# Delta stage of a two-block network kernel: key transfers through ACT's DMA queue, problems begun five steps ahead

### What does this kernel compute?

```python
def gated_delta_rule(...):
    ...
    def step(s, xs):
        qc, kc, vc, gc, bc = xs
        qc = jnp.repeat(qc, DN_GROUP, axis=1)
        kc = jnp.repeat(kc, DN_GROUP, axis=1)
        gcum = jnp.cumsum(gc, axis=-1)
        decay = jnp.exp(jnp.where(tri, gcum[..., :, None] - gcum[..., None, :], -jnp.inf))
        kk = jnp.einsum('bhid,bhjd->bhij', kc, kc)
        m = jnp.where(strict, bc[..., :, None] * kk * decay, 0.0)
        rhs = jnp.concatenate([vc * bc[..., None], kc * (bc * jnp.exp(gcum))[..., None]], axis=-1)
        sol = lax.linalg.triangular_solve(eye + m, rhs, left_side=True, lower=True, unit_diagonal=True)
        u, w = sol[..., :DN_HEAD_V], sol[..., DN_HEAD_V:]
        v_new = u - jnp.einsum('bhid,bhdv->bhiv', w, s)
        a_qk = jnp.einsum('bhid,bhjd->bhij', qc, kc) * decay
        o = (jnp.einsum('bhid,bhdv->bhiv', qc * jnp.exp(gcum)[..., None], s)
             + jnp.einsum('bhij,bhjv->bhiv', a_qk, v_new))
        tail = jnp.exp(gcum[..., -1:] - gcum)
        s = (s * jnp.exp(gcum[..., -1])[..., None, None]
             + jnp.einsum('bhjd,bhjv->bhdv', kc * tail[..., None], v_new))
        return s, o
```

### Which lines change?

`LEAD` goes from 4 to 5: `n = s + 5`. The work for the inverses of problems 2m and 2m + 1 moves from step 2m - 2 to the end of step 2m - 3, and their round trip through `inv_d` is put in SP's program of the step after. `keys_d` is written and read by ACT's queue: written at the end of the step in which the keys are made, read back in the next step. There are two buffers for the blocks, six for the decays and for the transposed keys. On PE and DVE the key work is spread over the step. The key matrix of the next problem now waits until both matrices of the one before have been written (`32 * x`). The diff, cut (indices `% 5` and `% 4` that only become `% 6` are left out):

```diff
-LEAD = 4
+LEAD = 5
...
+        self.AT.append([area(14336 + 512 * d, 512) for d in range(2)])
...
-        self.M = [silu_w[:, 0:512], silu_w[:, 512:1024], c2[:, 1024:1536], c2[:, 1536:2048]]
+        self.M = [silu_w[:, 0:512], silu_w[:, 512:1024], c2[:, 1024:1536], c2[:, 1536:2048],
+                  area(15360, 512), area(15872, 512)]
...
-        self.inv, self.inv_turned, self.half = blk[:, 0:256], vec[:, VEC["b_ada0"]:VEC["b_ada0"] + 256], blk[:, 256:320]
+        first = VEC["b_ada0"]
+        self.inv = [blk[:, 0:256], vec[:, first:first + 256]]
+        self.inv_turned, self.half = vec[:, first + 256:first + 512], blk[:, 256:320]
...
             if c is not None and c > 0:
                 self.pe_state_keys(pe, s, 1)
-            if n is not None:
-                self.pe_keys(pe, n, 0)
             if a is not None:
                 self.pe_turn(pe, a, 4)
             if c is not None:
                 self.pe_key_turn(pe, s)
             if n is not None:
-                self.pe_keys(pe, n, 1)
+                self.pe_keys(pe, n, 0)
             if a is not None:
                 self.pe_right(pe, a, 4)
             if c is not None:
...
                 self.pe_left(pe, a, 5)
             if c is not None and c > 0:
                 self.pe_queries(pe, s, 0)
-            if n is not None:
-                self.pe_turn_keys(pe, n)
             if a is not None:
                 self.pe_turn(pe, a, 5)
             if c is not None and c > 0:
                 self.pe_queries(pe, s, 1)
+            if n is not None:
+                self.pe_keys(pe, n, 1)
             if a is not None:
                 self.pe_right(pe, a, 5)
             if c is not None:
...
                 self.pe_turn(pe, a, 6)
             if c is not None and c < 3:
                 self.pe_state_next(pe, s, 0)
+            if n is not None:
+                self.pe_turn_keys(pe, n)
             if a is not None:
                 self.pe_right(pe, a, 6)
             if c is not None and c < 3:
...
-        def keys_out(x, lane, tile):
-            dst = bass.AP(tensor=keys_d.tensor, offset=(2 * x + lane) * 4 * KEYS_PITCH,
-                          ap=[[128, 128], [KEYS_PITCH, 4], [1, 128]])
-            sp.dma_start(dst, self.heads(tile)).then_inc(T["keys_out"], 16)
-
-        def own_blocks(x, lane):
-            src = bass.AP(tensor=keys_d.tensor, offset=(2 * x + lane) * 4 * KEYS_PITCH,
-                          ap=[[BASE * 128 + BASE, 32], [128, BASE], [1, BASE]])
-            at = 64 * lane + 32 * (x % 2)
-            dst = self.inv[at:at + 32, :].rearrange("p (r i) -> p r i", r=BASE)
-            sp.dma_start(dst, src).then_inc(T["blocks"], 16)
+                sp.dma_start(self.AT[x % 6][d], row_of(sums, x, d)).then_inc(T[f"rows{x % 3}"], 16)
...
-        for x in range(5):
+        for x in range(LEAD):
+            if x >= 3:
+                sp.wait_ge(T[f"rows{x % 3}"], 32)
             sum_rows(x)
-        for s in range(-LEAD, DELTA_STEPS):
-            n = self.problem(s + LEAD)
-            if s > 0:
+        for s in range(1 - LEAD, DELTA_STEPS):
+            n, m = self.problem(s + LEAD), self.batch(s - 1)
+            if s >= 0 and n is not None:
+                if s == 0:
+                    sp.wait_ge(T["v_copied"], DN_HEADS)
+                for d in range(2):
+                    if s > 0:
+                        sp.wait_ge(T[f"op{d}"], s)
+                sp.wait_ge(T[f"rows{n % 3}"], 32 * (n // 3))
+                sum_rows(n)
+            if s > 0 and s % 4 > 0:
                 for d in range(2):
                     sp.wait_ge(T[f"op{d}"], s)
-                if n is not None:
-                    sum_rows(n)
-                if s % 4 > 0:
-                    for d in range(2):
-                        sp.dma_start(self.QE[d], row_of(rows, s, d)).then_inc(T["qd"], 16)
-            m = self.batch(s)
+                    sp.dma_start(self.QE[d], row_of(rows, s, d)).then_inc(T["qd"], 16)
             if m is not None:
                 sp.wait_ge(T["inv"], m + 1)
-                for lane, tile in enumerate((self.inv, self.inv_turned)):
+                for lane, tile in enumerate((self.inv[m % 2], self.inv_turned)):
                     dst = bass.AP(tensor=inv_d.tensor, offset=(128 * m + 32 * lane) * 256, ap=[[64 * 256, 2], [256, 32], [1, 256]])
                     sp.dma_start(dst, tile[64 * lane:64 * lane + 64, :]).then_inc(T["inv_out"], 16)
                 sp.wait_ge(T["inv_out"], 32 * (m + 1))
...
                     if x > 1:
                         sp.wait_ge(T["id"], x - 1)
                     src = bass.AP(tensor=inv_d.tensor, offset=(128 * m + 64 * (x % 2)) * 256, ap=[[BASE, 128], [8 * 256, 8], [1, BASE]])
-                    if x % 2:
+                    if x > 0:
                         sp.wait_ge(T["inv_in"], 16 * x)
                     sp.dma_start(self.E[x % 2].rearrange("p (h i) -> p h i", h=8), src).then_inc(T["inv_in"], 16)
-            if n is not None:
-                sp.wait_ge(T["kr"], 2 * n + 2)
-                keys_out(n, 0, self.LTK)
-                sp.wait_ge(T["keys_out"], 32 * n + 16)
-                own_blocks(n, 0)
-                sp.wait_ge(T["mc"], n + 1)
-                keys_out(n, 1, self.M[n % 4])
-                sp.wait_ge(T["keys_out"], 32 * (n + 1))
-                own_blocks(n, 1)
 
     def batch(self, s):
 
-        return s // 2 + 1 if s % 2 == 0 and -2 <= s < DELTA_STEPS - 2 else None
+        return (s + 3) // 2 if s % 2 and -3 <= s <= DELTA_STEPS - 5 else None
 
...
             if a is not None:
                 self.act_mixed(act, a, 4)
+                self.act_turned(act, a, 4)
             if n is not None:
                 self.act_decays(act, n, 0)
-            if a is not None:
-                self.act_turned(act, a, 4)
-            if n is not None:
-                self.act_decays(act, n, 1)
+            if self.problem(s + LEAD - 1) is not None:
+                self.act_blocks_in(act, s + LEAD - 1)
             if c is not None:
                 self.act_tails(act, s)
                 self.act_new_values(act, s, 0)
...
             if c is not None:
                 self.act_new_values(act, s, 1)
             if n is not None:
-                self.act_turned_keys(act, n)
+                self.act_decays(act, n, 1)
             if a is not None:
                 self.act_turned(act, a, 5)
                 self.act_mixed(act, a, 6)
...
                 self.act_out(act, s)
             if a is not None:
                 self.act_turned(act, a, 6)
+            if n is not None:
+                self.act_turned_keys(act, n)
+                self.act_keys_out(act, n)
...
-        if x >= 4:
-            act.wait_ge(T["yp"], LEV * (x - 3))
-            act.wait_ge(T["keys_out"], 32 * (x - 3))
-        act.copy(self.M[x % 4], self.b["bank"](2)).then_inc(T["mc"], 1)
+        if x >= 6:
+            act.wait_ge(T["yp"], LEV * (x - 5))
+            act.wait_ge(T["keys_out"], 32 * (x - 5))
+        act.copy(self.M[x % 6], self.b["bank"](2)).then_inc(T["mc"], 1)
+
+    def keys_at(self, x, lane, dims):
+
+        return bass.AP(tensor=self.b["keys_d"].tensor, offset=(2 * x + lane) * 4 * KEYS_PITCH, ap=dims)
+
+    def act_keys_out(self, act, x):
+
+        T = self.S2
+        act.wait_ge(T["mc"], x + 1)
+        act.wait_ge(T["kr"], 2 * x + 2)
+        for lane, tile in enumerate((self.LTK, self.M[x % 6])):
+            act.dma_start(self.keys_at(x, lane, [[128, 128], [KEYS_PITCH, 4], [1, 128]]), self.heads(tile))\
+               .then_inc(T["keys_out"], 16)
+
+    def act_blocks_in(self, act, x):
+
+        T = self.S2
+        m = x // 2
+        act.wait_ge(T["keys_out"], 32 * (x + 1))
+        if m > 1:
+            act.wait_ge(T["inv_out"], 32 * (m - 1))
+        for lane in range(2):
+            at = 64 * lane + 32 * (x % 2)
+            dst = self.inv[m % 2][at:at + 32, :].rearrange("p (r i) -> p r i", r=BASE)
+            act.dma_start(dst, self.keys_at(x, lane, [[BASE * 128 + BASE, 32], [128, BASE], [1, BASE]]))\
+               .then_inc(T[f"blocks{m % 2}"], 16)
 
...
+            if a is not None:
+                self.dve_right(dve, a, 4)
             if n is not None:
                 self.dve_keys(dve, n, 0)
             if a is not None:
-                self.dve_right(dve, a, 4)
+                self.dve_left(dve, a, 5)
+                self.dve_right(dve, a, 5)
             if n is not None:
                 self.dve_keys(dve, n, 1)
             if a is not None:
-                self.dve_left(dve, a, 5)
+                self.dve_left(dve, a, 6)
             if m is not None:
                 self.dve_inverse_fours(dve, m)
-            if a is not None:
-                self.dve_right(dve, a, 5)
-            if m is not None:
-                self.dve_inverse_eights(dve)
-            if a is not None:
-                self.dve_left(dve, a, 6)
-            if m is not None:
-                self.dve_inverse_last(dve)
```

(80 more changed lines are left out.)

### Where does the old version spend its time?

How to read it: one execution, slowest core, us unless ns; L and a number is a source line. 1 busy time by engine, 2 the same in 40 slices (tenths; PEclk the granted TensorE clock), 3 DMA queues, 4 the chain that set the end, 5 groups by cost and what they waited for, 6 DMA issues and landing times.

```text
span 3156.7 us, 37412 instructions
## 1 busy us (share of the span) xinstructions
PE 2898.4 (92%) x14521; PEld 2259.9 (72%) x14521; DVE 1363.9 (43%) x2289; ACT 684.1 (22%) x1352; POOL 612.8 (19%) x481
## 2 busy tenths in 40 slices
PE   7999999998999999999667667899999999999999
PEld 3565488887767887444357667778688887698888
DVE  2245478753243341464445545566455312224100
ACT  1233121201232321332234334331100001221100
POOL 1000154543000000000022221344254441020000
PEclk8999999999999999999778878999999999999999
DMA  7446222223345435333212222212122223211343
GB/s 296 175 158 231 94 94 81 94 94 124 116 153 219 148 143 199 149 148 126 71 46 57 52 60 50 91 67 80 67 94 81 93 82 122 81 41 54 138 150 111
DMA packets 108330, 357.41 MB, mean 113 GB/s; under 512 B 41201, under 2 KB 60401, under 8 KB 69137
## 3 DMA queue, kind: packets, MB, share of 16 engines
q1 hardware_dynamic: 103328, 343.04, 30.9%
q10 hardware_dynamic: 3264, 7.01, 0.6%
q0 software_dynamic: 1584, 5.21, 0.6%
HBM read 344.62 MB, written 10.62 MB: 113 GB/s over the span
## 4 chain that ended last, share of the span: by engine, by line
PE 73%; issue 11%; DVE 5%; DMA 5%; ACT 3%; DVEq 1%; POOL 1%; SPq 0%; POOLq 0%; ACTq 0%
PE psum L2752 28%; PE psum L233 21%; PE psum L358 3%; PE psum L267 3%; PE psum L663 3%; PE psum L2308 2%; PE psum L493 1%; PE psum L1551 1%; DMA inv_d<-vec 1%; PE psum L520 1%; DMA ring<-in_stream 1%; DMA ring<-gsums 1%; ACT h_sb L1048 1%; PE psum L2409 1%; PE psum L505 1%
## 5 line engine op out<-in xcount | busy, mean ns | idle before, releaser
L233 PE MATMUL psum<-h_sb,ring 128*128 128x256 f32 (+1 forms) x2400 | 727.4, 464 | 18.9 <-ACT h_sb L1048 15.9
L233 PEld LDWEIGHTS psum<-h_sb,ring 128*128 128x128 f32 x2400 | 457.3, 192 | 276.8 <-issue 222.4
L2752 PE MATMUL psum<-arena,ring 128*128 128x256 f32 x1688 | 383.3, 379 | 0.2 <-DVE arena L2815 0.2
L2752 PEld LDWEIGHTS psum<-arena,ring 128*128 128x128 f32 x1688 | 321.2, 190 | 43.6 <-DVE arena L2815 0.6
L2752 PE MATMUL psum<-arena,c 128*128 128x256 f32 x1080 | 249.0, 379 | 0.0
L2752 PEld LDWEIGHTS psum<-arena,c 128*128 128x128 f32 x1080 | 205.4, 190 | 29.4 <-issue 1.9
L233 PE MATMUL psum<-arena,ring 128*128 128x256 f32 x992 | 217.7, 383 | 9.4 <-DVE arena L1018 4.7
L233 PEld LDWEIGHTS psum<-arena,ring 128*128 128x128 f32 x992 | 190.6, 192 | 36.5 <-DVE arena L1018 5.1
L1924 POOL TENSOR_TENSOR ring<-ring,c 128x512 f32<-128x512 f32 x32 | 39.9, 1269 | 886.4 <-DMA ring<-gsums 886.4
L2752 PE MATMUL psum<-h_sb,ring 128*128 128x256 f32 x688 | 157.4, 383 | 8.4 <-DVE kst L2831 8.4
L2767 POOL TENSOR_TENSOR rows<-ring 128x512 f32<-128x512 f32 (+1 forms) x39 | 52.8, 1353 | 550.3 <-DVE arena L2795 333.3
(11 more groups left out here) (326 smaller groups left out, 4155.2 us busy)
## 6 DMA issues: line engine op xcount, KB each, us to landing
ring<-in_stream SPq DMA_DIRECT2D x302, 1024.0 KB, 4.8
ring<-gsums SPq DMA_DIRECT2D x32, 256.0 KB, 4.5
arena<-decays SPq DMA_DIRECT2D x24, 256.0 KB, 4.9
keys_d<-kst SPq DMA_DIRECT2D x16, 256.0 KB, 2.4
x_sb<-in_x ACTq DMA_DIRECT2D x1, 2048.0 KB, 19.2
arena<-in_rpb POOLq DMA_DIRECT2D x32, 64.0 KB, 8.4
keys_d<-silu_w SPq DMA_DIRECT2D x8, 256.0 KB, 2.3
keys_d<-c SPq DMA_DIRECT2D x8, 256.0 KB, 2.4
```

The costliest lines, as they stand in the source:

```text
L233: ins = pe.matmul(out_ap, lhs(k), rhs(k), start=first and k == 0, stop=last and k == nk - 1)
L2752: ins = pe.matmul(dst, self.seven_weights(n, i, k, nk), self.seven_moving(x, sums, i, k, nk), start=first and j == 0 and k == 0, stop=last ...
```

### How long did it take before?

| what | before |
|---|---|
| time, median of 3 runs | 3173.05 us (3173.04 to 3178.51) |
| the profiled execution's own time | 3158.86 us |
| its span | 3156.7 us |
| PE busy over the span | 2898.4 us (92%) |
| DVE, ACT, POOL busy over the span | 1363.9, 684.1, 612.8 us |
| the delta stage, 1530 to 2031 us: length | 501 us |
| PE, DVE, ACT, POOL busy in it | 338.25, 251.13, 183.41, 105.55 us |
| granted clock in it, as a share of full speed | 0.81 |
| DMA share in it | 0.24 |

### What did the forecast say?

The prediction took the delta stage to be bound by a ring of waits through DRAM, then by TensorE: 106 us saved in twelve steps, about 7 more at the end, some 3 given back, net 110, so 3063 us (range 3035 to 3095).

### Faster or slower?

Change in run time: -2.8%.

The changed kernel takes 3083.54 us (median of 4 runs, 3082.99 to 3090.2) against 3173.05 us; the ratio is 0.9723, with a 95% interval of 0.9701 to 0.9745. The forecast was 3063 us with a range of 3035 to 3095 us. The two profiled executions differ by 75 us in span, less than the medians: single executions of the kernel before lie between 3158.86 and 3178.51 us, and the profiled one was the fastest of them. The ratio is that of the means of the runs.

What follows compares the result with a forecast made beforehand.

Steps and rivals of the forecast that it cites:

- The bound, read from the waits: Delta stage, 501 us: bound by waits through DRAM, GpSimd waiting 124.0 us for inverses and 81.2 us for rows of gsums.
- TensorE's work: Delta stage, twelve steps: 1790 instructions at 0.118 us each, 211 us at full clock, the limit once both waits leave.
- ring of waits through DRAM: Delta stage, each second step: inverses written to inv_d (4.59 us), read back (2.27 us), spread by GpSimd, needed at once.
- the second wait: GpSimd's 81.2 us wait for rows of gsums, queued on SP behind the inverses' reads and key matrices; should leave the path.
- The allowance of 15%: Twelve delta steps: added to 211 us for DVE's inversion, ACT's issues and a clock below full, giving 243 us, 106 less.
- The ends of the stage: Delta stage: first steps wait for both key matrices, giving back some 3 us; last inverse's round trip saves about 7 us.
- the last round trip: End of the delta stage: the last inverse's way through DRAM, whose removal from the path saves about 7 us more.
- The sum: Delta stage: 106 us saved in twelve steps, about 7 more at the end, some 3 given back; net 110 us.
- The way to the other side: ACT waits for key transfers ahead of the state's tails, 12 us in each of 20 steps: about 3200 us; slower: 0.04.

### Why was the prediction right, and where its size was off?

**The main cause.** The change was worth 89.5 us (3173.05 to 3083.54 us), and the main cause is that an inverse now ends a whole step before its first use. With that step of slack taken back, and every other part of the change left in, the kernel took 3156.91 us, 0.9964 of the kernel before, which ran beside it at 3166.4 us; with the slack the ratio is 0.9723. So without the slack all but 0.4% of the 2.8% is lost, and in the traces 66.6 of the 82.3 us by which the stage had become shorter. In that kernel TensorE waited 88.5 us in six places for the inverses' way through DRAM and GpSimd; with the change it does not wait for them at all. The 88.5 us are more than the 45.3 us of the kernel before, although the way took 10.0 us in both, because the change ends the inversion later in its step; the slack is what makes that harmless. What the slack alone would bring, with the old orders and buffers, is not shown. With the slack kept and the key matrices put back into SP's queue the kernel took 3088.75 us, 0.9762, so the second DMA queue is not the cause.

**The bound, read from the waits: right.** The prediction said that the stage was bound not by TensorE's work but by a ring of waits through DRAM, since GpSimd waited 124 us for the inverses and 81 us for the rows of gsums, and that both would leave the path. They left TensorE's path: it had waited 45.3 us for the inverses and 46.8 us by way of ACT for the rows, and its idle time in twelve steps fell from 106.6 to 48.8 us. GpSimd itself still waits 57.6 us for inverses and some 128 us for rows, so its waits were a sign of the ring and not its price. The prediction's means against the second wait, key transfers taken out of SP's queue, is not what removed it: with the keys back in that queue GpSimd waited 144.7 us for rows, and TensorE only 5.4 us for the copies that had cost it 46.8. In the program what stands between is ACT's order, which now has the copy for TensorE ahead of the decays that need the rows. That this, or the further buffers, is the reason was not tried by itself.

**TensorE's work: right.** 1790 instructions in twelve steps were forecast, 211 us at full clock; there were 1800. They took 225.9 us, as the granted clock was 0.91 of full speed. The clock was to be covered by the allowance.

**The allowance of 15%: the step that was mis-sized.** It was to cover DVE's inversion, ACT's issues and the clock with 32 us and gave 243 us for twelve steps; they took 274.6 us, so the term was 63.6 us and not 32: 14.9 us for TensorE's work at the granted clock, and 48.8 us idle, of which 29.8 us are waits for DVE's state update and output sum and 18.4 us waits for ACT's copies between the products of an inverse. The largest cause is DVE's inversion: without its two later parts the twelve steps took 235.8 us, 38.8 less, for 34.0 us of DVE work. The prediction took TensorE as the limit once the round trip was off the path. DVE is busy for only 181 of the 275 us, but the levels of the inverse, the state update and the output sum all pass through DVE in program order, and TensorE waits for each. Where the inversion stands does not help: with its last part behind the state update, TensorE's wait moved from the state update (19.8 to 4.5 us) to the output sum (10.0 to 24.3 us) and the ratio was 0.9748 against 0.9723, with intervals that overlap. ACT's issues and waits were a smaller part, if any: with its reads of the blocks put later in the step the twelve steps were 9.5 us shorter in the trace, and the ratio was 0.9721, no different.

**The ends of the stage: about right.** Filling the pipeline was to give back 3 us and the last round trip to save 7; the start of step 0 is 3.5 us later, and the last four steps are 10.8 us shorter.

**The sum.** 3 back, 106 and 7 saved made 110 us; the trace has 3.5 back, 74.8 and 10.8 saved, 82.0 us in the stage. The time moved by 89.5 us by medians and by 75 us between the two profiled executions. The stages ahead and behind have the same program in the changed kernel and its variants, and in single executions the time ahead of the stage lay between 1538.1 and 1551.6 us and the time behind it between 1124.0 and 1132.8 us. The profiled execution after had the longest time behind, 7.0 us more than before, with the clock at 0.95 instead of 0.99 right behind the stage. So the total came out 7.5 us nearer to the forecast (89.5 of 110 us) than the stage did (82.0 of 110 us), and that part is luck.

**The way to the other side: not taken.** ACT was to lose time waiting for key transfers. It does wait, 1.2 to 1.7 us before the tails in several steps, far from the 12 us a step that would have turned the result.

The Trainium skill's page "DMA: Bandwidth & Descriptors" says, under "Issuing engines are not separate DMA queues", that spreading transfers over issuing engines saves only the time in the sequencer. By that rule the queue's part of the change brings little, and the kernel with keys on SP's queue agrees: 0.9762 against 0.9723, with intervals that overlap. Of the 12.2 us that the twelve steps lost there, 10.5 us are TensorE's waits for GpSimd's work on rows that SP's program sends behind the keys. The same page, under "Rules for kernel authors", advises to issue a transfer early and wait for it late; taking back the step between the inverses' end and their use cost 2.4% of the time here.

### What carries over to other kernels?

A short round trip through DRAM between two engines is dear by where it stands, not by its bandwidth: give its result a whole step of slack before splitting queues (without the slack 0.4% was left of 2.8%, without the second queue 2.4%). Where several waits stand one behind the other, price them by what the bottleneck engine waits for, not by the waits of the engine in between: GpSimd still waits here, and it costs next to nothing. When the waits are gone, an engine that is idle for a third of the time may still set the pace, because other engines wait for it in program order; its side work then cost its whole length plus what the clock lost, and moving it within the step only moved the wait. Price such work by taking it out, not by its share of busy time.

### What did the runs show of the hardware?

TensorE's granted clock was higher where it was less idle, and that is part of each gain: with 30%, 18% and 9% of the twelve steps idle (the kernel before, the changed one, and the one without the later parts of DVE's inversion) the mean granted clock was 0.84, 0.91 and 0.99 of full speed, between levels of 1.2 and 2.4 GHz, and about 1800 instructions took 242.9, 225.9 and 214.7 us. The idle share alone does not fix it: with DVE's last part moved it was 17% at a clock of 0.94, with ACT's reads moved 16% at 0.92.

The write of a key matrix took about twice as long on ACT's queue. DMA issues of the kernel after (queue, count, KB each, median us from issue to landing), then of the variant with the keys on SP's queue. In both the two matrices of a problem are sent one right after the other:

```profile
keys_d<-kst ACTq DMA_DIRECT2D x16, 256.0 KB, 4.3
...
keys_d<-silu_w ACTq DMA_DIRECT2D x6, 256.0 KB, 5.7
```

```profile
keys_d<-kst SPq DMA_DIRECT2D x16, 256.0 KB, 2.3
keys_d<-silu_w SPq DMA_DIRECT2D x6, 256.0 KB, 2.7
```

On ACT's queue they are issued while SP's rows of gsums and decays are in flight; on SP's they go ahead of these. That this is the reason was not tried. ACT reads the blocks back early in the next step and stood 1.2 to 1.7 us for the write in five of the twelve steps, 7.0 us in all.
